# Claims in two tables of half the units each, and gates handed on by place, in a product-key expert layer

### What is the reference?

```python
q = (xc @ w_peer_q).reshape(C, 8, 2, 128)                 # 8 heads, two half keys
s1, s2 = q[:, :, 0] @ sub_keys_1.T, q[:, :, 1] @ sub_keys_2.T
v1, i1 = top_k(s1, 16); v2, i2 = top_k(s2, 16)
best, pos = top_k(v1[..., :, None] + v2[..., None, :], 16)  # of 256 candidates
eidx = expert (i1 * 128 + i2) of each pick                  # 128 picks a token
g = softmax(best)
h = einsum('cd,ced->ce', xc, expert_u[eidx])
y = einsum('ce,ced->cd', gelu(h) * g, expert_v[eidx])
x = layer_norm(2 ** 0.25 * x + y)
```

### What does the change do?

There are now two tables, side by side: units 0 and 1 claim in the first, 2 and 3 in the second (256 f32 a key). A pick looks both up in one pass; if it is alone in its own half, the sum of the other half decides. So a pair is also found where three or four picks ask for an expert, if they fall 2 and 1, or 2 and 2, on the halves, and pairs inside unit 0 count too. The reading of a look-up is split: VectorE multiplies two picks by two halves with the second key's one-hot (`cut`), and ScalarE sums each 128 columns (`sum_up`). The second look-up is gone: the guest posts its gate straight to the host's partition and pick number (`post`, 16 matmuls of 64 columns). The look-ups are spread over V tiles, one group of two picks each.

```diff
...
                 for k in range(TOPK):
-                    m = pe.matmul(sc[:, 0, 0:NKEY], hot_a[:, k, :], claims[:, k, :], start=unit == 0 and k == 0,
-                                  stop=unit == UNITS - 1 and k == TOPK - 1)
+                    c = NKEY * (unit // 2)
+                    m = pe.matmul(sc[:, 0, c:c + NKEY], hot_a[:, k, :], claims[:, k, :], start=unit % 2 == 0 and k == 0,
+                                  stop=unit % 2 == 1 and k == TOPK - 1)
                 m.then_inc(claimed, 1)
...
...
+            def look_up(unit, lo, hi):
+
+                pe.wait_ge(table_ready, 1)
+                for group in range(lo, hi):
+                    n = LOOKS * unit + group
                     if n < 2:
                         pe.wait_ge(ln_set, 8)
                     else:
                         pe.wait_ge(look_read, n - 1)
-                    if not again:
-                        pe.wait_ge(first_t_ready, 4 * unit + group + 1)
-                    for q in range(4):
-                        m = pe.matmul(z[:, group % 2, P * q:P * q + P], hot_at[:, 4 * group + q, :],
-                                      (gates if again else table)[:, :], start=True, stop=True)
+                    pe.wait_ge(first_t_ready, 4 * unit + group // 2 + 1)
+                    for q in range(2):
+                        c = HALVES * NKEY * q
+                        m = pe.matmul(z[:, group % 2, c:c + HALVES * NKEY], hot_at[:, 2 * group + q, :],
+                                      table[:, :, :].rearrange("p h b -> p (h b)"), start=True, stop=True)
                     m.then_inc(looked, 1)
 
-            def post_gates(unit):
-
-                pe.wait_ge(gates_weighed, unit + 1)
+            def post(unit):
+
+                pe.wait_ge(posts_ready, unit + 1)
                 if unit == 0:
                     pe.wait_ge(keys_read, UNITS - 1)
                 else:
                     pe.wait_ge(gates_ready, unit)
                 for k in range(TOPK):
-                    m = pe.matmul(yps[:, 0:NKEY], hot_a[:, k, :], claims[:, k, :], start=k == 0, stop=k == TOPK - 1)
-                m.then_inc(gated, 1)
+                    m = pe.matmul(yps[:, 0:UNITS * TOPK], hot_a[:, k, :], posts[:, k, :], start=k == 0, stop=k == TOPK - 1)
+                m.then_inc(posted, 1)
 
...
             turn_first(0)
-            look_up(0)
-            post_gates(0)
+            look_up(0, 0, LOOKS)
+            post(0)
             for b in range(2):
                 pe.matmul(sc[:, b, :], alpha_i[:, :], x1[:, b, :], start=True, stop=False)
             beside = {
-                (0, 3): lambda: (turn_first(1), look_up(1)), (0, 6): lambda: post_gates(1), (0, 8): lambda: look_up(1, True),
-                (0, 15): lambda: turn_first(2), (1, 0): lambda: look_up(2), (1, 2): lambda: post_gates(2),
-                (1, 4): lambda: look_up(2, True),
-                (1, 7): lambda: (turn_first(3), look_up(3)), (1, 9): lambda: post_gates(3), (1, 11): lambda: look_up(3, True),
+                (0, 0): lambda: turn_first(1), (0, 2): lambda: look_up(1, 0, 2), (0, 13): lambda: post(1),
+                (1, 2): lambda: turn_first(2), (1, 3): lambda: look_up(2, 0, 2), (1, 10): lambda: post(2),
+                (1, 14): lambda: turn_first(3), (1, 15): lambda: look_up(3, 0, 2), (2, 8): lambda: post(3),
             }
+            for group in range(2, LOOKS):
+                beside[0, 2 + group] = lambda group=group: look_up(1, group, group + 1)
+                beside[1, 2 + group] = lambda group=group: look_up(2, group, group + 1)
+                beside[2, group - 2] = lambda group=group: look_up(3, group, group + 1)
...
+            def sum_up(unit):
+
+                for group in range(LOOKS):
+                    act.wait_ge(look_cut, LOOKS * unit + group + 1)
+                    for q in range(2):
+                        for half in range(HALVES):
+                            k, c = 2 * group + q, NKEY * (HALVES * q + half)
+                            m = act.activation(z[:, group % 2, c:c + NKEY], z[:, group % 2, c:c + NKEY], ACT.Copy,
+                                               accum_out=found[:, half, k:k + 1])
+                    m.then_inc(look_read, 1)
...
             first_out(0)
+            sum_up(0)
             unit_gelu(1)
             unit_gelu(2)
             first_out(1)
-            first_out(2)
+            sum_up(1)
             unit_gelu(3)
-            first_out(3)
+            for unit in range(2, UNITS):
+                first_out(unit)
+                sum_up(unit)
...
...
+            def cut(unit, group):
+
+                dve.wait_ge(looked, LOOKS * unit + group + 1)
+                bank = z[:, group % 2, :].rearrange("p (q h b) -> p q h b", q=2, h=HALVES)
+                dve.tensor_tensor(bank, bank, hot_b[:, 2 * group:2 * group + 2, :].unsqueeze(2)
+                                  .to_broadcast([P, 2, HALVES, NKEY]), ALU.mult).then_inc(look_cut, 1)
 
             def decide(unit):
 
-                read_out(unit, found)
-                link(dve.tensor_tensor(other[:, :], found[:, :], names(unit), ALU.subtract))
+                dve.wait_ge(look_read, LOOKS * (unit + 1))
+                mine, theirs = found[:, unit // 2, :], found[:, 1 - unit // 2, :]
+                link(dve.tensor_tensor(other[:, :], mine, names(unit), ALU.subtract))
+                link(dve.scalar_tensor_tensor(out=alone[:, :], in0=other[:, :], scalar=0.0, in1=theirs,
+                                              op0=ALU.is_equal, op1=ALU.mult))
+                link(dve.tensor_tensor(other[:, :], other[:, :], alone[:, :], ALU.add))
                 dve.scalar_tensor_tensor(out=eid[:, :], in0=half_id[:, unit, 0, :], scalar=float(NKEY), in1=half_id[:, unit, 1, :],
                                          op0=ALU.mult, op1=ALU.add)
                 dve.tensor_copy(other_i[:, 0, :], other[:, :])
-                if unit == 0:
-                    dve.tensor_scalar(later[:, :], other[:, :], CLAIM + TOPK * P - 0.5, None, ALU.is_gt)
-                else:
-                    dve.tensor_tensor(later[:, :], other[:, :], names(unit), ALU.is_gt)
+                dve.tensor_tensor(later[:, :], other[:, :], names(unit), ALU.is_gt)
                 link(dve.tensor_scalar(few[:, :], other[:, :], CLAIM + PICKS - 0.5, None, ALU.is_lt))
                 dve.scalar_tensor_tensor(out=paired[:, :], in0=other[:, :], scalar=CLAIM - 0.5, in1=few[:, :],
                                          op0=ALU.is_gt, op1=ALU.mult)
-                dve.tensor_scalar(other_i[:, 1, :], other_i[:, 0, :], T - 1, None, ALU.bitwise_and)
                 link(dve.tensor_tensor(guest[:, :], later[:, :], few[:, :], ALU.mult))
-                dve.tensor_copy(token[:, :], other_i[:, 1, :])
-                dve.tensor_tensor(host[:, :], paired[:, :], guest[:, :], ALU.subtract)
                 dve.scalar_tensor_tensor(out=expert_v[:, unit, :], in0=guest[:, :], scalar=float(ABSENT), in1=eid[:, :],
                                          op0=ALU.mult, op1=ALU.add).then_inc(expert_v_ready, 1)
+                dve.tensor_tensor(host[:, :], paired[:, :], guest[:, :], ALU.subtract)
+                dve.tensor_scalar(other_i[:, 1, :], other_i[:, 0, :], T - 1, None, ALU.bitwise_and)
+                dve.tensor_scalar(other_i[:, 2, :], other_i[:, 0, :], P - 1, None, ALU.bitwise_and)
+                link(dve.tensor_scalar(other_i[:, 3, :], other_i[:, 0, :], 7, None, ALU.logical_shift_right))
+                dve.tensor_copy(token[:, :], other_i[:, 1, :])
+                dve.tensor_copy(place_p[:, :], other_i[:, 2, :])
+                link(dve.tensor_scalar(other_i[:, 4, :], other_i[:, 3, :], UNITS * TOPK - 1, None, ALU.bitwise_and))
+                link(dve.tensor_copy(place_k[:, :], other_i[:, 4, :]))
 
             def send(unit):
 
+                dve.wait_ge(first_turned, 4 * unit + 4)
+                dve.tensor_tensor(hot_a[:, :, :], con[:, K_COUNT:K_COUNT + P].unsqueeze(1).to_broadcast([P, TOPK, P]),
+                                  place_p[:, :].unsqueeze(2).to_broadcast([P, TOPK, P]), ALU.is_equal)
                 dve.wait_ge(gelu_done, unit + 1)
-                dve.wait_ge(claimed if unit == 0 else gated, UNITS if unit == 0 else unit)
                 link(dve.tensor_tensor(coef[:, 0, :], share[:, unit, :], hid_g[:, unit, :], ALU.mult))
                 link(dve.tensor_tensor(coef[:, 1, :], coef[:, 0, :], guest[:, :], ALU.mult))
-                weighed_claims(unit, coef[:, 1, :], gates_weighed)
-                link(dve.tensor_tensor(coef[:, 2, :], coef[:, 0, :], coef[:, 1, :], ALU.subtract))
-
...
+                dve.tensor_tensor(coef[:, 2, :], coef[:, 0, :], coef[:, 1, :], ALU.subtract)
+                link(dve.tensor_tensor(posts[:, :, :], con[:, K_COUNT:K_COUNT + UNITS * TOPK].unsqueeze(1)
+                                       .to_broadcast([P, TOPK, UNITS * TOPK]),
```

(115 more changed lines are left out.)

### Where does the old version spend its time?

One profiled execution on the slowest core, in us unless ns is written; L12 is line 12 of the kernel. 1 busy time (PEld: TensorE's weight loads), 2 busy tenths in 40 slices (PEclk: granted clock), 3 DMA queues, 4 the chain that ended last, 5 costly groups with the idle time before them and its releaser, 6 DMA issues. The chain is left out here.

```text
span 737.2 us, 6679 instructions; the slowest of 8 cores (729.1 to 737.2 us)
## 1 busy us (share of the span) xinstructions
PE 499.1 (68%) x2604; PEld 221.4 (30%) x2604; DVE 372.7 (51%) x854; ACT 65.2 (9%) x139; POOL 200.6 (27%) x135
## 2 busy tenths in 40 slices
PE   3899998998666766597913035043668579799974
PEld 0122333333111212255602034030444255543211
DVE  0500497411000100249789999999989757640002
ACT  0000012542000010011010001000100000100000
POOL 0000000000000000005383455668855823135400
PEclk9899999999999999897856565566879889999998
DMA  8999999999999999999999999999999999869994
GB/s 241 339 343 337 346 337 338 343 341 340 337 344 343 339 345 339 342 339 342 341 329 342 343 338 337 321 332 339 345 335 341 325 342 343 294 210 325 347 340 156
DMA packets 35221, 241.43 MB, mean 328 GB/s; under 512 B 5186, under 2 KB 5442, under 8 KB 5990
## 3 DMA queue, kind: packets, MB, share of 16 engines
q0 software_dynamic: 18432, 124.92, 49.8%
q1 hardware_dynamic: 16758, 116.09, 46.4%
HBM read 249.78 MB, written 0.52 MB: 340 GB/s over the span
## 5 line engine op out<-in xcount | busy, mean ns | idle before, releaser
L381 POOL DMA_INDIRECT ring<-exp_u,expert x64 | 111.8, 1746 | 288.0 <-DVE expert L1186 209.9
L752 PE MATMUL sc<-ring,spread 128*64 128x512 f32 x512 | 124.0, 633 | 41.7 <-DMA ring<-exp_v,expert_v 41.7
L1305 DVE SCALAR_TENSOR_TENSOR ring<-ring,x 128x2048 f32<-128x2048 f32 x64 | 143.2, 2289 | 11.4 <-DMA ring<-exp_u,expert 11.2
L385 POOL DMA_INDIRECT ring<-exp_v,expert_v x64 | 87.3, 1365 | 83.3 <-PE sc L752 69.5
L415 PE MATMUL z<-ring,xT 128*64 128x512 f32 x384 | 90.6, 602 | 19.9 <-DMA ring<-weights 19.8
L752 PEld LDWEIGHTS sc<-ring,spread 128*64 128x64 f32 x512 | 35.9, 143 | 120.9 <-issue 61.4
L668 PE MATMUL sc<-claims,hot_a 128*128 128x128 f32 x128 | 21.7, 349 | 53.8 <-DVE claims L1203 53.8
L712 PE MATMUL yps<-claims,hot_a 128*128 128x128 f32 x128 | 24.2, 376 | 33.9 <-DVE claims L1203 33.9
L415 PEld LDWEIGHTS z<-ring,xT 128*64 128x64 f32 x384 | 24.4, 136 | 72.3 <-issue 36.9
L415 PE MATMUL z<-ring,mT 128*64 128x512 f32 x128 | 31.0, 604 | 16.2 <-DMA ring<-weights 15.4
L1109 DVE BATCH_NORM_STATS2 bank_stat<-sc 128x6 f32<-128x512 f32 x2 | 1.4, 700 | 72.7 <-PE sc L752 72.6
(11 more groups left out here) (247 smaller groups left out, 528.2 us busy)
## 6 DMA issues: line engine op xcount, KB each, us to landing
ring<-weights SPq DMA_DIRECT2D x108, 1024.0 KB, 33.6
xT<-x_t SPq DMA_DIRECT2D x1, 1152.0 KB, 11.7
ring<-exp_u,expert POOLq DMA_INDIRECT x64, 24.9
ring<-exp_v,expert_v POOLq DMA_INDIRECT x64, 24.7
out<-y SPq DMA_DIRECT2D x2, 256.0 KB, 2.1
xT<-x_t SPq DMA_DIRECT2D x1, 384.0 KB, 3.7
par<-params SPq DMA_DIRECT2D x1, 272.0 KB, 14.3
con<-consts SPq DMA_DIRECT2D x1, 172.0 KB
```

The source lines that it names most:

```text
L381: pool.indirect_dma_start(ring[n % RING][:, :], None, exp_u, bass.IndirectOffsetOnAxis(ap=expert[:, unit, k:k + 1], axis=0)).then_inc(gath ...
L385: pool.indirect_dma_start(ring[n % RING][:, :], None, exp_v, bass.IndirectOffsetOnAxis(ap=expert_v[:, unit, k:k + 1], axis=0), bounds_chec ...
L752: m = pe.matmul(sc[T * e:T * e + T, b, :], spread[:, unit, k, :], w[:, c:c + B], start=False, stop=last)
L1305: dve.scalar_tensor_tensor(out=row, in0=row, scalar=1.0, in1=x2[:].rearrange("p c f -> p (c f)"), op0=ALU.mult, op1=ALU.mult, accum_out=hi ...
```

### What were the times without the change?

| | before |
|---|---|
| median of 3 runs | 740.25 us (739.45 to 742.08) |
| the profiled execution's own time | 738.98 us |
| its span on the slowest core | 737.2 us (cores 729.1 to 737.2) |
| TensorE busy | 499.1 us, 68% |
| VectorE busy | 372.7 us, 51% |
| ScalarE busy | 65.2 us, 9% |
| moved by DMA | 241.43 MB, mean 328 GB/s |

### Faster or slower?

The kernel needs nearly the same time, 0.41% less.

| | before | after |
|---|---|---|
| median of 11 runs | 740.25 us (738.87 to 742.08) | 737.10 us (735.66 to 739.06) |
| the profiled execution's own time | 738.98 us | 736.70 us |
| its span on the slowest core | 737.2 us | 734.9 us |
| moved by DMA | 241.43 MB | 238.61 MB |
| busy: TensorE, ScalarE | 499.1, 65.2 us | 513.3, 103.9 us |

The ratio is 0.9959, with a 95% interval of 0.9947 to 0.9972: 3 us less, where 10 were forecast. All ratios in this document leave out executions in which the cores of one die ran slower as a group.

What follows compares the result with a forecast made beforehand. The prediction took DMA to bound the block almost throughout but for one hole, with TensorE then setting the pace from unit 1's V tiles. From 740.25 us it took off 6 us for the hole and 4 for rows: 730 us, 722 to 739.

Steps and rivals of the forecast that it cites:

- the hole in the transfers: DMA around 640 to 660 us, its busy share down to 0.60, 0.27 and 0.61; three stretches lose 7.6 us.
- A ring of 14 tiles, 42 us of transfers, should cover the later decision: V-tile ring: 14 tiles, some 42 us of DMA, should cover `decide` coming later through ScalarE's sums.
- the 6 us that the forecast took for the closed hole: DMA around 640 to 660 us: closing the hole was taken as 6 us saved.
- TensorE ends near 721 us: From unit 1's first V tile, about 597 us: tiles 83, look-ups and turns 21, posts 10 to 12, waits 10.
- TensorE would set the pace: From unit 1's first V tile TensorE sets the pace; DMA without the hole would be ready some 5 us earlier.
- Some 250 more rows are shared, worth 6 us, of which 4 show: V gathers: 250 more shared rows, 2 MB, 6 us at 340 GB/s; 4 us taken as still showing.
- ScalarE's sums delay the decision: 15 us a unit: Look-up reading: 32 sums a unit of 277 + 186 ns, 15 us against VectorE's 5, so `decide` comes later.
- The other side: the chain outlasts the ring, and the hole moves and grows: Units 2 and 3: cut, sum, decide, send, post outlast the ring; hole behind unit 2, 20 us; 746 us; slower 0.08.

### Why the forecast of 730 us was wrong, and where the time went

**The main cause.** Units 2 and 3 are decided too late. The gathers of a unit's V tiles wait for the list of rows that `decide` writes, and a look-up that is spread beside seven V tiles, and starts later, delays that list: 620 instead of 599 us for unit 2, 670 instead of 634 for unit 3, with GpSimd idle for 23.6 and 12.4 us. So the hole in the transfers, which the change was expected to close, came back as two, and larger: 11.8 us of idle DMA instead of 8.9 on the profiled core. TensorE lost 12.3 us to two waits that hang on the same decisions. With the look-ups of units 2 and 3 two groups between V tiles, and nothing else changed, both holes closed, TensorE's waits fell to 3.0 us, and the kernel took 0.9876 (0.9815 to 0.9936) of the time before, against 0.9959. That is some 6 of the 7 us that were missed, 2 to 11 by the interval. No run closed the holes and kept TensorE's waits, so how the 6 us divide between the two is not shown. The time did fall, as forecast, but no more than fewer rows alone make it fall: with about as many left out and nothing else changed, the kernel before took 0.9959 too. What follows takes the forecast's steps one by one.

- *A ring of 14 tiles, 42 us of transfers, should cover the later decision.* This is the step that failed: it covered some 20 us. When the last gather of unit 1 was issued, at 597.7 us, the slots were given out, but some held tiles that had landed and waited for TensorE, and without the shared rows a tile is 0.86 MB and not 1. From then until the next gather was issued, at 622 us, DMA moved 7.8 MB, or nine such tiles, which at 340 GB/s is 23 us. It was 0.95 busy from 610 to 620 us, and 0.72 from 620 to 630. With two look-up groups between V tiles the same gap was 19.0 us, and DMA stayed at 0.99 or more. A ring covers only what hasn't landed yet. So the 6 us that the forecast took for the closed hole became 3 us lost.
- *TensorE ends near 721 us.* It ended at 727.05 in the profile. From 593.1 us, 134 us went to 46 V tiles (86 us, or 1.87 us each, not 1.73), two hand-overs (14.2, not 10 to 12), two waits before them (12.3, not 10), and look-ups and turns (21.5, as estimated). In the waits the granted clock fell. TensorE stood still for 7.9 us before the first hand-over, and the clock was 0.50 during it (626.7 to 633.8 us). The 16 matmuls of the hand-over took 443 ns each, where the last ones took 237 ns at a granted clock of 1.00 once four more tiles were put ahead of them and the wait was gone. The factor is 1.87, near the 2 between the levels of 1.2 and 2.4 GHz. The Trainium skill, "TensorE: Matmul & The Clock Gate" (Part 1: The HAM clock gate), calls the half-rate clock the default that activity releases; by that rule a wait is paid twice, and the traces agree.
- *TensorE would set the pace.* It does in the changed kernel, but not alone. With the last hand-over four V tiles later TensorE saved the wait and half of the matmuls' time, and the time didn't move (0.9960): it then waited 8.2 us for tiles. TensorE and DMA meet within some 2 us, and both hang on the decisions.
- *Some 250 more rows are shared, worth 6 us, of which 4 show.* The profiled core shared 344 more, 2.82 MB, or 8.3 us at 340 GB/s. They are worth less than their bytes: with about as many rows left out of the kernel before, and nothing else, it took 0.9959 of its time, 3 us less. With as many more left out of the changed kernel nothing moved (0.9954). Rows that are saved ahead of a hole make it longer: in the kernel before it grew from 6.4 to 12.7 us (mean of four cores), and the two holes of the changed kernel from 10.5 to 13.6 (mean of eight). Only rows behind it count: 67 us of transfers follow it in the kernel before, so that 4.9% fewer rows there are worth 3.3 us, an estimate that fits the 3 measured. With the holes closed, the same edit seemed to be worth about 1.3% (0.9746 against 0.9876), but these are ratios from two chips, so the size is not shown.
- *ScalarE's sums delay the decision: 15 us a unit.* The mechanism was misplaced. A sum of 128 columns and its reading took 264 and 187 ns, but overlapped, so that four take 1.2 us, or 10 us a unit, and the next group comes only after 2.93 us. TensorE's order of look-ups and V tiles sets the pace, not ScalarE: two groups at a time, with the same sums, took 21.3 us from the turn of the one-hots to the list instead of 27.3 (11.8 and 9.2 before the change), and decided unit 3 ten microseconds earlier. For the single instruction the Trainium skill, "ScalarE: Activation LUTs" (What ACT_TABLE_LOAD costs), states 186 ns and 0.833 ns a column, less 93 ns where two overlap. By that I estimate 293 ns for 128 columns alone and 200 ns for an overlapped one; the trace's 264 ns lies between them, and the measurement decides.
- *The other side: the chain outlasts the ring, and the hole moves and grows.* This was the right mechanism, given as the unlikely case, at 746 us. The holes reached 12 us on the profiled core instead of 20, and the time fell instead of rising. Why they stayed smaller, no run shows.

Left open: VectorE has more to do for unit 0 now, and DMA was 0.96 busy at 319 GB/s from 500 to 540 us on the profiled core, where it was 0.99 at 342. That may be 2 to 3 us more; no run took it away. Nor was it tried whether the second table and the direct hand-over, without the new order, gain anything, or what an earlier turn gains with the look-ups spread as they are.

### What carries over to other kernels?

Where a gather waits for a decision that another engine computes, the deadline isn't the length of the ring but the transfers still under way when the list is needed; take it from the times at which tiles land. Work that is spread thinly between tiles to keep the slots flowing also delays its own result, so compare the two in a run: two groups at a time were better here than one. Bytes that are saved ahead of a stretch where the queue runs dry aren't time saved: close the hole first, and then cut the bytes.

### What did the runs show of the hardware?

A row left out by the bounds check keeps its place in the queue as a small packet: the gathers show 18,432 packets in every kernel, and on core 1 those under 512 bytes went from 5,186 to 5,531 with the change and to 5,869 with more rows left out. The 345 more are the 344 rows of the missing bytes.

In the changed kernel, a hand-over of 16 matmuls with 64 columns took 7.09 us after a wait, at a granted clock of 0.50. With the last hand-over four V tiles later it took 3.79 us behind a run of V tiles, at 1.00. Before the change, 16 with 128 columns took 6.38 and 5.46 us after shorter waits of 3.6 us, at a mean of 0.58 and 0.68, so the clock cost more here than half the columns gave.
